# Extra quad of keys shared by a core's two tiles, and partial softmaxes merged at the end

**Profiler page.** How to read it: one execution, slowest core, us unless ns; L and a number is a source line. 1 busy time by engine, 2 the same in 40 slices (tenths; PEclk the granted TensorE clock), 3 DMA queues, 4 the chain that set the end, 5 groups by cost and what they waited for, 6 DMA issues and landing times.

```text
span 579.8 us, 9761 instructions; the slowest of 8 cores (575.0 to 579.8 us)
## 1 busy us (share of the span) xinstructions
PE 530.2 (91%) x3643; PEld 457.6 (79%) x3643; DVE 421.3 (73%) x995; ACT 335.0 (58%) x624; POOL 71.8 (12%) x47
## 2 busy tenths in 40 slices
PE   2898998889989988999998998899999999999993
PEld 2897985556665665877887896899999999999992
DVE  3589678999999998977345534487777777777785
ACT  2464337679958755556567634456555554655653
POOL 1000000000000006500000000113223313322310
PEclk9998999899999998999999999999999999999998
DMA  7984031001210210000002101644665556556541
GB/s 230 277 295 135 1 109 73 1 0 40 72 37 3 72 47 27 2 1 1 1 1 74 37 1 36 193 146 148 183 215 174 178 195 188 179 179 209 166 135 72
DMA packets 18479, 59.91 MB, mean 103 GB/s; under 512 B 2816, under 2 KB 3840, under 8 KB 18304
## 3 DMA queue, kind: packets, MB, share of 16 engines
q1 hardware_dynamic: 18432, 59.29, 32.3%
HBM read 58.23 MB, written 1.05 MB: 102 GB/s over the span
## 4 chain that ended last, share of the span: by engine, by line
PE 60%; DVE 27%; ACT 4%; DMA 4%; issue 3%; SPq 1%; DVEq 0%; ACTq 0%
PE ps L881 10%; PE ps L510 10%; PE ps L511 9%; PE ps L512 9%; DVE junk L1417 5%; PE ps L803 5%; PE ps L788 3%; DMA xq<-in_xq 3%; PE ps L600 2%; DVE passed L1430 2%; PE ps L542 2%; DVE cnt L1433 2%; DVE prob L1666 2%; DMA wraw<-in_w_up 2%; DVE junk L1420 2%
## 5 line engine op out<-in xcount | busy, mean ns | idle before, releaser
L510 PE MATMUL ps<-h2H,wL 128*128 128x260 f32 x352 | 100.4, 285 | 0.0
L511 PE MATMUL ps<-h2L,wH 128*128 128x260 f32 x352 | 99.7, 283 | 0.0
L512 PE MATMUL ps<-h2H,wH 128*128 128x260 f32 x352 | 99.1, 282 | 0.0
L927 ACT ACTIVATE wH<-wraw 128x1024 fp32r<-128x1024 f32 x74 | 77.7, 1055 | 23.4 <-PE ps L512 17.8
L482 POOL TENSOR_TENSOR wL<-wraw,wH 128x1024 fp32r<-128x1024 f32 x22 | 52.8, 2401 | 263.3 <-ACT wH L927 263.3
L1247 DVE TENSOR_TENSOR wL<-wraw,wH 128x1024 fp32r<-128x1024 f32 x52 | 65.5, 1260 | 23.1 <-ACT wH L927 23.1
L510 PEld LDWEIGHTS ps<-h2H,wL 128*128 128x128 f32 x352 | 66.2, 188 | 0.8
L511 PEld LDWEIGHTS ps<-h2L,wH 128*128 128x128 f32 x352 | 66.1, 188 | 0.8
L512 PEld LDWEIGHTS ps<-h2H,wH 128*128 128x128 f32 x352 | 66.4, 189 | 0.0
L542 PE MATMUL ps<-wckR,xraw 128*128 128x192 f32 x256 | 48.9, 350 | 15.0 <-DVE wckR L1268 10.5
L542 PEld LDWEIGHTS ps<-wckR,xraw 128*128 128x128 f32 x256 | 45.4, 205 | 15.3 <-issue 13.4
(11 more groups left out here) (303 smaller groups left out, 1163.1 us busy)
## 6 DMA issues: line engine op xcount, KB each, us to landing
wraw<-in_w_up SPq DMA_DIRECT2D x44, 512.0 KB, 4.3
wraw<-in_w_down SPq DMA_DIRECT2D x22, 512.0 KB, 3.7
xraw<-in_x_keys SPq DMA_DIRECT2D x16, 512.0 KB, 9.1
wraw<-in_w_in SPq DMA_DIRECT2D x12, 512.0 KB, 3.2
wraw<-in_w_o SPq DMA_DIRECT2D x8, 512.0 KB, 3.2
xq<-in_xq SPq DMA_DIRECT2D x1, 1168.0 KB, 14.7
y<-yo SPq DMA_DIRECT2D x4, 256.0 KB, 2.0
wckR<-in_w_ck SPq DMA_DIRECT2D x1, 768.0 KB, 7.7
```

The lines of the kernel that those rows point to most:

```text
L510: T.matmul(out, aL, bH, start=start, stop=False)
L511: T.matmul(out, aH, bL, start=False, stop=False)
L512: return T.matmul(out, aH, bH, start=False, stop=stop)
L927: A.activation(part_hi(u), raw(u), ACT.Copy).then_inc(w_hi, 1)
```

**Starting point.**

| what | value |
|---|---|
| time, median of 3 runs | 582.15 us (582.12 to 583.24) |
| profiled execution: its own span | 579.8 us (cores 575.0 to 579.8) |
| granted clock, median of each die | 0.988, 0.988 |
| TensorE busy | 530.2 us, 91% |
| VectorE busy | 421.3 us, 73% |
| ScalarE busy | 335.0 us, 58% |
| GpSimd busy | 71.8 us, 12% |
| first and last start of a subtraction with maximum | 222.1 and 333.3 us |

**Task.**

```python
rel = relu(einsum("bqid,bsd->bqis", qi, k_idx))          # 8 index heads of 64
score = einsum("bqi,bqis->bqs", wi, rel)
admissible = key_chunk[None, :] <= (qpos // 64)[:, None]  # chunk-causal
score = where(admissible[None], score, -inf)
vals, idx = top_k(score, 256)
c_sel = c[idx]                                            # shared latent of 128
logits = einsum("bqhc,bqkc->bqhk", ql, c_sel) * scale     # 8 heads
logits = logits - slopes[:, None] * abs(qpos - idx)
p = softmax(where(valid, logits, -inf))
o_lat = einsum("bqhk,bqkc->bqhc", p, c_sel)
x = x + concat(o_lat @ w_uv, pooled) @ w_o
x = x + conv_glu_ffn(rmsnorm(x))
```

**Modification.** A's scores and attention cover the first 512 keys, B's the first 1536. A third row of work, X, covers one more quad: for cores 0 to 3 it belongs to tile B (keys 1536 to 2047), for cores 4 to 7 to tile A (keys 512 to 1023), whose latents the host puts in the last key tiles. The one program picks by factors 0 and 1 from the core's constants: GpSimd blends the queries of A and B into X's, and X's scores are copied behind both tiles' for the search. Attention has 8 quads of A, then for each head three of B and one of X, 40 in all. The value product has its operands changed over, so that tokens lie on partitions; each of A, B and X has a maximum of its own, and for each four heads the parts are scaled by exponentials of their lags and merged, transposed and projected. The exponentials go two quads ahead of the turns, and the probabilities have a ring of eight quads.

```diff
-        INDEX = [(j, h, k0) for j in range(2) for h in range(H) for k0 in range(0, KEYS[j], 1024)]
-        HALO_INDEX = 3
+        INDEX = [("B", 0), ("B", 1), ("A", 0), ("B", 2), ("A", 1), ("B", 3), ("X", 0), ("A", 2), ("B", 4), ("X", 1), ("A", 3),
+                 ("B", 5), ("X", 2), ("A", 4), ("X", 3), ("B", 6), ("A", 5), ("X", 4), ("A", 6), ("X", 5), ("X", 6), ("X", 7),
+                 ("B", 7), ("A", 7)]
+        ROWS = {"A": 0, "B": 1, "X": 3}
+        QI_BANK = (0, 1, 3, 4)
+        X_LAST = INDEX.index(("X", H - 1))
+        HALO_INDEX = 1
...
+        def lg(n):
+            k = rank_in_kind(n)
+            if INDEX[n][0] == "B":
+                return ps[:, 3 * (k % 2):3 * (k % 2) + 3, :].rearrange("p b n -> p (b n)")
+            return ps[:, 6 + k % 2]
...
+        UNITS = [("A", h) for h in range(H)] + [(kind, h) for h in range(H) for kind in ("B", "X")]
+        QUAD_UNITS = [(kind, h, q) for kind, h in UNITS for q in (range(B_QUADS) if kind == "B" else (0,))]
+        NQ = len(QUAD_UNITS)
+        MAX_ROW = {"A": 0, "B": 1, "X": 2}
+        def key_quad(i):
+            kind, h, q = QUAD_UNITS[i]
+            return B_QUADS if kind == "X" else q
+        def quad_of(kind, h, q=0):
+            return QUAD_UNITS.index((kind, h, q))
+        def group_end(kind, g):
+            return quad_of(kind, 4 * g + 3, B_QUADS - 1 if kind == "B" else 0)
+        def ahead(i):
+            return min(NQ, i + (3, 4)[i] if i < 2 else i + 5)
...
+        BESIDE = {i: [] for i in range(NQ)}
+        for i, kind, *at in (
+                (0, "mask", 0), (0, "ties"), (0, "mask", 1), (1, "mask", 2), (2, "mask", 3), (3, "mask", 4), (4, "mask", 5),
+                (4, "mask", 6), (5, "mask", 7), (5, "mask", 8), (6, "mask", 9), (6, "evacuate", 0), (8, "halo_mask", 0),
+                (9, "halo_query"), (9, "halo_mask", 1), (9, "dist"), (10, "halo_mask", 2), (9, "evacuate", 1),
+                (11, "halo_logits"), (11, "halo_max"), (12, "halo_row"), (12, "halo_rowmax"), (13, "halo_back"),
+                (13, "halo_bias"), (14, "halo_exp"), (15, "halo_turn"), (15, "halo_turn_copy"), (15, "halo_sums"),
+                (16, "halo_value"), (17, "halo_norm"), (18, "halo_out"), (17, "pool", 0), (18, "pool", 1), (19, "pool", 2),
+                (20, "pool", 3), (23, "lags", 0), (24, "lag_exp", 0), (24, "shares", 0), (25, "own", 0, 0), (26, "own", 0, 1),
+                (26, "merge", 0, 0), (27, "merge", 0, 1), (27, "o_turn", 0, 0), (28, "o_turn", 0, 1), (28, "out", 0, 0),
+                (29, "out", 0, 1), (30, "out_weight", 0), (32, "out_weight", 1), (34, "out_weight", 2)):
+            BESIDE[i].append((kind,) + tuple(at))
         def value_steps():
...
+            steps, issued = [], 0
+            for i in range(NQ):
+                while issued < ahead(i):
+                    steps.append(("logits", issued))
+                    issued += 1
+                steps.append(("turn", i))
+                if i:
+                    steps.append(("value", i - 1))
+                steps += BESIDE[i]
+            return steps + [("lags", 1), ("value", NQ - 1), ("lag_exp", 1), ("shares", 1), ("own", 1, 0), ("own", 1, 1),
+                            ("merge", 1, 0), ("merge", 1, 1), ("project_pooled", 0), ("o_turn", 1, 0), ("project_pooled", 1),
+                            ("o_turn", 1, 1), ("out", 1, 0), ("project_pooled", 2), ("out", 1, 1), ("project_heads",)]
...
+        def o_bank(kind, g):
+            return ps[:, {"A": (2, 3), "B": (2, 6), "X": (3, 7)}[kind][g]].rearrange("p (h n) -> p h n", h=4)
...
+            def blend(out, of_a, of_b, done, n):
+                spare = p0[:].rearrange("p s n -> p (s n)")[:, 0:2 * P].rearrange("p (h n) -> p h n", h=2)
+                G_.tensor_scalar(spare, of_a, pos[:, IN_A:IN_A + 1], None, ALU.mult)
+                link(G_.tensor_scalar(out, of_b, pos[:, IN_B:IN_B + 1], None, ALU.mult))
+                G_.tensor_tensor(out, spare, f(out), ALU.add).then_inc(done, 1)
+                pool.wait_ge(done, n)
+            pool.wait_ge(c_loaded, 16 * NCONST)
+            for m in range(4):
+                pool.wait_ge(qi_lo, 2 * m + 2)
+                two = slice(2 * m, 2 * m + 2)
+                blend(qiX[:, two], f(qiS[:, two, 0, CONV_HALO:]), f(qiS[:, two, 1, CONV_HALO:]), qx_blended, m + 1)
             pool.wait_ge(invc_loaded, 16)
+            pool.wait_ge(ql_lo, H)
             pool.wait_ge(d_ready, 1)
+            for m in range(4):
+                two = slice(2 * m, 2 * m + 2)
+                blend(qlXH[:, two], f(qlH[:, two, 0, CONV_HALO:]), f(qlH[:, two, 1, CONV_HALO:]), qlx_ready, 2 * m + 1)
+                blend(qlXL[:, two], f(qlL[:, two, 0, CONV_HALO:]), f(qlL[:, two, 1, CONV_HALO:]), qlx_ready, 2 * m + 2)
...
-            for n, (j, h, k0) in enumerate(INDEX):
+            for n, (kind, h) in enumerate(INDEX):
                 if n == HALO_INDEX:
                     halo_scores()
-                if n == HALO_INDEX + 3:
+                if n == HALO_INDEX + 1:
 
                     pe.wait_ge(ih_relu, 1)
                     T.matmul(ps[:, 7], BD[:], relH[:], start=True, stop=True).then_inc(ih_sum, 1)
 
...
+                pe.wait_ge(qi_lo, 8 if n else 4)
+                if kind == "X":
+                    pe.wait_ge(qx_blended, h // 2 + 1)
+                if same_banks_before(n) is not None:
+                    pe.wait_ge(lg_free, same_banks_before(n) + 1)
+                elif kind != "B":
+                    pe.wait_ge(ih_free, 1)
                 out = lg(n)
-                q = qiS[:, h, j, CONV_HALO:]
-                for b in range(2):
+                q = qiX[:, h] if kind == "X" else qiS[:, h, ROWS[kind], CONV_HALO:]
+                k0 = B_KEYS if kind == "X" else 0
+                for b in range(B_QUADS if kind == "B" else 1):
...
+            def logits(i):
+                kind, h, q = QUAD_UNITS[i]
+                if i == 1:
                     keep_clock(6)
...
+                if i >= 2:
+                    pe.wait_ge(ttr_done, i - 1)
+                if kind == "X":
+                    pe.wait_ge(qlx_ready, 2 * (h // 2) + 2)
+                    qh, ql = qlXH[:, h], qlXL[:, h]
+                else:
+                    qh, ql = [t[:, h, ROWS[kind], CONV_HALO:] for t in (qlH, qlL)]
+                keys = slice(key_quad(i) * QK, (key_quad(i) + 1) * QK)
+                three(ps[:, i % 2], qh, ql, cTH[:, keys], cTL[:, keys], True, True).then_inc(lq_full, 1)
...
+            def value(i):
+                kind, h, q = QUAD_UNITS[i]
+                g = h // 4
+                if h % 4 == 0 and q == 0 and kind != "A":
+                    if g == 0:
+                        pe.wait_ge(a_copied, 1 if kind == "B" else 2)
+                    else:
+                        pe.wait_ge(ht_copied, 1)
+                        pe.wait_ge(hw_lo, 1)
+                        pe.wait_ge(mix_lo, 4)
+                pe.wait_ge(pt_copied, i + 1)
+                out = o_bank(kind, g)[:, h % 4]
+                for b in range(4):
+                    ins = T.matmul(out, pt[:, i % 4, b * P:(b + 1) * P], cK[:, 4 * key_quad(i) + b],
+                                   start=(h % 4 == 0 and q == 0 and b == 0),
+                                   stop=(b == 3 and (kind != "B" or q == B_QUADS - 1)), skip_group_check=True)
                 ins.then_inc(pv_done, 1)
...
+            def o_turn(g, t):
+                pe.wait_ge(x_merged, 2 * g + t + 1)
+                out = tr_slot("o_turn")
+                for h in range(4):
+                    ins = T.transpose(out[:, h * P:(h + 1) * P], merged[:, t, h], ident[:])
+                ins.then_inc(tr_full, 1)
...
+            tr = Count()
+            def exponentials(i):
+                kind, h, q = QUAD_UNITS[i]
+                row = MAX_ROW[kind]
+                act.wait_ge(nb_ready, UNITS.index((kind, h)) + 1)
+                into = {"A": lsum[:, 0, h:h + 1], "B": lsumB[:, h, q:q + 1], "X": lsumX[:, h:h + 1]}[kind]
+                A.activation(prob_quad(i), prob_quad(i), ACT.Exp, bias=nb[:, row, h:h + 1], scale=2.0 ** -(h + 1),
+                             accum_out=into).then_inc(exp_done, 1)
+            def turn(i):
+                if i >= 4:
+                    act.wait_ge(pv_done, i - 3)
+                act.wait_ge(tr_full, tr.n + 1)
+                A.activation(pt[:, i % 4], ps[:, 4 + tr.n % 2], ACT.Copy).then_inc(pt_copied, 1)
                 tr.up()
...
+                if i + 2 < NQ:
+                    exponentials(i + 2)
+            def evacuate(g):
+                act.wait_ge(pv_done, group_end("A", g) + 1)
+                A.activation(oA[:, g], ps[:, 2 + g], ACT.Copy).then_inc(a_copied, 1)
+            def lag_exp_(g):
+                act.wait_ge(lag_ready, g + 1)
+                A.activation(lag[:, g], lag[:, g], ACT.Exp).then_inc(lag_exp, 1)
+            def own(g, t):
+                act.wait_ge(share_ready, g + 1)
+                if t:
```

(152 more changed lines are left out.)

287 lines of the change are left out of this document (109 added, 178 removed).

**Forecast.** VectorE was taken to bound the index scores and early attention, TensorE the attention after the masks. Gains of 3 (scores), 3 (early mask) and 11 us (attention) made 17 us, so 565 us, eight times in ten 556 to 574 us.

**Effect.** The edit saved 1.3% of the run time.

| what | before | after |
|---|---|---|
| time, median | 582.69 us (4 runs, lowest 582.12) | 576.00 us (4 runs, lowest 573.57) |
| the comparable runs, three of each: median | 582.15 us | 574.36 us |
| their ratio | | 0.9868, 95% interval 0.9842 to 0.9894 |
| core 0 of the profiled execution: span, granted clock | 575.9 us, 0.991 | 568.5 us, 0.972 |

The forecast was 565 us, 17 us less than before, with 574 us as the upper end of its range; the kernel gained 1.3%, about 8 us.

The account below looks back on a forecast made before the run.

Parts of the forecast that it names:

- the index scores go by VectorE: Index stage: VectorE's adds set the time, 26 us instead of 31 in proportion to columns; net gain 3 us.
- My way to a slower end: Early attention: TensorE, starved by VectorE, falls to its lower clock; 21 us more, about 586 us; chance of slower 0.05.
- The early tile's mask: Between search and first logits: mask passes halve from 1024 to 512 keys; gain 3 us.
- Attention: Attention and its tail: eight quads fewer give 16.8 us; after losses and savings, net gain 11 us.
- The price per quad: Attention once the masks are done: TensorE is full, 2.09 us from one quad's turn to the next.
- The first eight quads: Start of attention: late masks on VectorE make these take about 24 us, not TensorE's 17; 7 us of gain lost.
- Exponentials two quads ahead: Attention: issuing exponentials earlier saves waits of turns, 2 us.
- The tail: End of attention: lags, exponential, shares, scaling and merge in a row beside the pooled projection; 1 us lost.
- small steps and copies: Index scores: two copies of the extra quad, blended weights and a later second unit take back 2 us.

**Why the prediction was wrong.**

**The main cause: in the index stage TensorE and VectorE waited for each other, because of how the PSUM banks were dealt out.** The forecast took 3 us off that stage, because VectorE set its pace and had less to add. VectorE's adds did fall from 30.8 to 26.4 us, but the stage grew from 35.8 to 42.9 us. A unit is one head's scores of one row of work, and a place is the set of banks that it fills until VectorE has added it. The change gave tile B two places of three banks, and tile A, the extra quad and the halo (the four tokens ahead of a tile) two single banks together, where before three places of two banks served all units and the halo had two banks of its own. TensorE runs its units in a fixed order, and may write a place only once VectorE has added what was there. It waited 10.9 us for that, and VectorE in turn waited 13.8 us for units to add, against 2.5 us before. With the same 40 quads in three places of two banks and the halo apart, the stage took 31.3 us and the kernel 561.8 us, ratio 0.962 to before: about 22 us gained, more than the 17 forecast. So the arrangement, with the fall of the clock that came with it, is the cause of the 11.6 us that part the two stages. That a place less can cost much of this is shown in the fast arrangement alone: with only its third place taken away, the stage took 38.8 us and the ratio was 0.977. How the 11.6 us divide in the changed kernel, between its places, B's wide pieces, the order and the halo in shared banks, no run shows. The Trainium skill, PSUM — Partial Sum Buffer, Specifications (TRN2), has eight banks of 2 KiB per partition, and both arrangements fill all eight; the measured stages show that how they are dealt out decides.

The step that failed is that the index scores go by VectorE, in proportion to the columns that it adds. I read from the page before which engine was nearly full (32.2 of 36 us), and carried it over to an arrangement with other buffers, without following the units from product to relu to add. For places of two banks, rows of the kernel before would have told: four products (0.9 us), a relu (1.1 us) and an add (1.3 us) hold a place for 3.3 us. With three places that is 1.1 us per unit, under the add's 1.28 us, so VectorE sets the pace; with two it is 1.65 us, and it doesn't. The same count would not have found the changed kernel's loss. A B unit holds its banks for 4.7 us (products 1.4, relu 1.5, add 1.8 us in the rows after), a small one for about 1.9 us; divided by two places, that is 2.4 us and twice 0.95 us for each head, and VectorE needs 3.3 us. By this count either kind of place would have kept up alone. What it leaves out is the fixed order, in which each kind waits behind the other, as the waits around 116 to 119 us show: a small unit waits 2.5 us for an add that stands behind the relu and the add of a B unit.

**The clock came on top, and its share is open.** In the changed kernel the granted clock was 0.88, 0.89 and 0.77 in the three parts of the stage; each fall came behind a wait of TensorE (of 3.3, 1.7 and 2.5 us), and some 30 products took 0.2 us longer each, 6 us of TensorE's time. The Trainium skill, TensorE: Matmul & The Clock Gate, section What's actually happening, says that the clock is held down by default and activity releases it; the trace agrees, as the products were 0.43 us apart behind these three waits and 0.23 us elsewhere, also behind a wait of 1.4 us. Cores of one kernel price it: the changed stage took 42.1 us on the core at 0.88 and 42.9 to 43.6 us on three at 0.84, and in the run with the exponentials one quad ahead, where the stage is the same, 41.6 to 42.2 us on five cores at 0.88 and 43.2 to 43.7 us on three at 0.84. With two places of two banks and spare products in the gaps, five cores held 1.00 and took 38.6 to 38.7 us, and three at 0.96 took 40.0 to 40.2 us. So the clock counts, but even at 1.00 the stage stayed 7 us above the 31.3 us of three places; there the waits are most of the loss. An estimate for the changed kernel: the three engines' queues are run through in order with the durations of its rows (a product every 0.23 us, relus 0.66 and 1.52 us, adds 0.74 and 1.82 us, the small steps as they stand, 0.1 us at each hand-over). At full clock this gives 31 us for three places (31.3 measured at 1.00), 34 us for the stage before (34.5 measured on the core at 1.00), 38 us for two places (38.1 to 39.0 measured at 0.96), and 39 to 40 us for the changed kernel. That would leave 3 to 4 of its 42.9 us to the clock; no run tests it. With one swap in the order the stage stayed at 42.6 us on core 0: it saved 1 to 2 us on the two cores at a like clock, and the clock fell to 0.76 to 0.80 on the other six. My way to a slower end had the clock fall in attention; it fell in the index stage.

**Nothing of note was given back elsewhere:** with the index stage of before and the new attention the kernel took 568.1 us, ratio 0.973, with 36.9 us in the index stage, 95.0 us in the search and 120.2 us in attention.

**The early tile's mask**, halved: 3 us forecast, and search and mask together took 2.3 us less on core 0. The mechanism held, the size within 1 us.

**Attention:** 11 us forecast, 13.2 us measured. The price per quad held (2.09 us forecast, 2.03 us measured from turn to turn late in attention). The first eight quads were forecast at 24 us, as VectorE makes the late masks beside them; from the first turn to the ninth, 230.2 to 256.6 us, it is 26.4 us, 2 us more than was put down. Exponentials two quads ahead were mis-sized: 2 us forecast. Waits of turns for exponentials fell from 20.2 us to 0.5 us, and with the exponentials put back to one quad ahead, and nothing else changed, they were 11.6 us and attention 3 to 5 us longer. The tail, forecast to lose 1 us, gained: from the last turn to the first residual add 13.9 us became 12.4 us, as the scaling and merging ran beside the pooled projection.

**The steps ahead of the stage:** 2 us were allowed in all for small steps and copies. The first add came 2.0 us later on core 0, and the two copies took 1.1 us. How much of the 2.0 us is the change is not settled, since that start varies by 3 us between cores in the profile of before. The blending does not explain it: with three places of two banks and the same blending the first add came at 85.6 us on core 0, against 86.3 us before and 88.3 us in the changed kernel, whose first unit is wider.

**What to carry to other kernels.**

An engine that is 96% busy under one set of buffers (17.2 of 18 us late in the stage before) is not the limit under another. When a change re-deals PSUM banks, add up product, relu and add for one place and divide by the number of places. Here that tells that VectorE sets the pace with three places and not with two. Where units of different kinds have places of their own and one fixed order, the count is not enough; run the order through by hand, engine by engine. Uniform places in one ring, with small units paired to fill a place, kept three under way in six banks and took 31.3 us; separate places by kind kept two of each in eight banks and took 42.9 us. A wait filled by a swap in the order came back in part at the next unit and in a lower clock.

**What the runs showed of the hardware.**

VectorE and GpSimd took longer over some instructions where they overlapped, at 81 to 84 us, where GpSimd blended queries. VectorE's scaling of 512 columns took 0.94 us beside GpSimd's add, but 0.41 us with GpSimd idle, and also 0.41 us beside GpSimd's scaling; GpSimd's add took 1.31 us there and elsewhere 0.73 us, its scaling 1.13 and elsewhere 0.92 us. The arrangement with three places has the same 0.94 and 1.31 us. Core 0 of the changed kernel, timelines of both:

```profile
81.75 0.41 DVE L1473 TENSOR_SCALAR scA<-scA 128x512 f32<-128x512 f32 x1
...
83.15 0.94 DVE L1473 TENSOR_SCALAR scX<-scX 128x512 f32<-128x512 f32 x1
84.01 0.41 DVE L1473 TENSOR_SCALAR scH<-scH 128x512 f32<-128x512 f32 x1
```

```profile
79.53 0.73 POOL L538 TENSOR_TENSOR qiX<-p,qiX 128x256 fp32r<-128x256 f32 x1
...
81.28 1.13 POOL L537 TENSOR_SCALAR qiX<-qiS,pos 128x256 fp32r<-128x256 f32 x1
82.50 1.31 POOL L538 TENSOR_TENSOR qiX<-p,qiX 128x256 fp32r<-128x256 f32 x1
```

The overlap is what the rows show; that it is the cause was not tested by a run.
